# A two-layer trunk: attention hand-overs and row spreads by transposes, dt folded into the mixers' decay matrices

### What is the reference?

```python
def ssd_scan(x, dt, a, bm, cm, h0):            # once forward, once on flipped tokens
    xd = chunks(x * dt[..., None])
    a_cs = cumsum(dt * a)                       # within a chunk
    decay = where(causal, exp(a_cs_i - a_cs_j), 0)
    y = einsum('bhcls,bcshp->bclhp', einsum('bclhn,bcshn->bhcls', cm, bm) * decay, xd)
    st = einsum('bclhn,bhcl,bclhp->bchpn', bm, exp(a_end - a_cs), xd)
    ...                                         # states run over the chunks, then
    y = y + einsum('bclhn,cbhpn,bhcl->bclhp', cm, h_in, exp(a_cs))

def na_latent(h, P, o, k_ctx, v_ctx):           # 4 query blocks per head, 256 local and 128 context keys
    p = softmax(concat([q @ k_loc * scale + bias, q @ k_ctx * scale]))
    return (p_loc @ v_loc + p_ctx @ v_ctx) @ P['na_w_out'][o]

def rmsnorm(x, g):                              # five times
    return x * rsqrt(mean(x * x) + EPS) * g
```

### What was edited?

Five parts. (1) Spreads: the matmuls against the identity in `norm_spread` become transposes; in attention DVE now writes the reciprocals 64 times over (`rsum` as 128x128 per block, one buffer in place of two), and one transpose per block takes the place of two matmuls. (2) Start of attention: the scores of block 0 go between the halves of the last query tile, its `scored` ahead of the last query's take-over, its `probs` ahead of the last split, and POOL makes the first bias tables ahead of four low splits. (3) End of attention: ACT issues the stores of keys and values before the blocks, and the first three of eight chunks of x are loaded back on their own once the scores are taken. (4) Mixer: dt is multiplied into the decay matrices, forward and backward are added, and one unweighted copy of x takes the place of two weighted ones. (5) The count of DVE steps per mixer pair follows.

```diff
-                t.matmul(ps[:, bank + 1, 0:P], rinv_t[:, LC, 0:1].broadcast_to([P, P]), ident[:], start=True, stop=True
-                         ).then_inc(S["rinv_spread"], 1)
+                t.transpose(ps[:, bank + 1, 0:P], rinv_t[:, LC, 0:1].broadcast_to([P, P]), ident[:]).then_inc(S["rinv_spread"], 1)
...
-                    for r in range(4):
+                    for q in range(3):
                         for h in range(2):
                             hc = slice(64 * h, 64 * h + 64)
-                            lhs = xdw[:, r, n, hc] if r < 2 else hin[:, r - 2, n, hc]
-                            rhs = mbuf[:, 2 * h + r, cols] if r < 2 else cs[:, 2 * h + r - 2, cols]
+                            lhs = xdw[:, 0, n, hc] if q == 0 else hin[:, q - 1, n, hc]
+                            rhs = mbuf[:, 2 * h, cols] if q == 0 else cs[:, 2 * h + q - 1, cols]
...
-                for r in range(2):
-                    for h in range(2):
-                        mm = t.matmul(ps[64 * h:64 * h + 64, 4, 2 * P:3 * P], xdw[:, r, LC, 64 * h:64 * h + 64],
-                                      mbuf[:, 4, (2 * h + r) * P:(2 * h + r + 1) * P], start=(r == 0), stop=(r == 1))
+                for h in range(2):
+                    mm = t.matmul(ps[64 * h:64 * h + 64, 4, 2 * P:3 * P], xdw[:, 0, LC, 64 * h:64 * h + 64],
+                                  mbuf[:, 4, 2 * h * P:2 * h * P + P], start=True, stop=True)
...
                     def decayed(u):
                         dve.wait_ge(S["seg_exp"], 5 * j + u + 1)
-                        ins = tt(mbuf[:, u, :], mbuf[:, u, :], gm[:, u % 2, lat_cols], ALU.mult)
+                        for n in range(LC):
+                            cols = slice(n * P, n * P + P)
+                            ins = stt(mbuf[:, u, cols], mbuf[:, u, cols], colv[:, n, K_DT, u % 2, u // 2:u // 2 + 1], gm[:, u % 2, cols],
+                                      ALU.mult, ALU.mult)
+                        st.did(ins)
                         ins = tt(cs[:, u, :], cs[:, u, :], bc[:, 2 + g, LAT0:T], ALU.mult)
+                        if u % 2 == 1:
+                            st.wait()
+                            ins = tt(mbuf[:, u - 1, :], mbuf[:, u - 1, :], mbuf[:, u, :], ALU.add)
...
                         for r in range(2):
-                            weighted(K_DT, r, r, lo, hi, src)
-                            ins = weighted(K_END, r, 2 + r, lo, hi, src)
-                        return ins
+                            weighted(K_END, r, 1 + r, lo, hi, src)
+                        return v.tensor_copy(xdw[:, 0, lo:hi, :], src)
...
                     whole_tile(SLOT_QKV + part * C, i, s, TILE_QKV + part * C, 4, s,
+                               between=(lambda: scores(0)) if (part, i, s) == (2, 1, 3) else None)
...
                 for b in blocks:
-                    for h in range(2):
-                        out = ps[64 * h:64 * h + 64, 7 if ctx else 6, P if ctx else b * P:2 * P if ctx else b * P + P]
-                        mm = t.matmul(out, rsum[:, i % 2, b, h:h + 1].broadcast_to([P, 64]), ident[:], start=True, stop=True)
+                    out = ps[:, 7, P:2 * P] if ctx else ps[:, 6, b * P:b * P + P]
+                    mm = t.transpose(out, rsum[:, b, :], ident[:])
...
-                v.reciprocal(rsum[:, i % 2].rearrange("p b h -> p (b h)")[:, u0:u1], sums[:, 2 * NC * i + u0:2 * NC * i + u1]
-                             ).then_inc(S["sums_inverted"], 1)
+                v.reciprocal(rsum[:].rearrange("p b (h d) -> p (b h) d", h=2)[:, u0:u1, :],
+                             sums[:, 2 * NC * i + u0:2 * NC * i + u1].unsqueeze(2).broadcast_to([P, u1 - u0, 64])).then_inc(S["sums_inverted"], 1)
...
+            sp.wait_ge(S["scores_taken"], 2 * BLOCKS)
+            sp.dma_start(x[:, 0:EARLY * T], x_dram[:, 0:EARLY * T]).then_inc(S["x_early"], 16)
             sp.wait_ge(S["o_low"], C)
             sp.wait_ge(S["k_stored"], 32)
-            sp.dma_start(x[:], x_dram).then_inc(S["x_reloaded"], 16)
+            sp.dma_start(x[:, EARLY * T:C * T], x_dram[:, EARLY * T:C * T]).then_inc(S["x_reloaded"], 16)
...
             for m in range(C):
+                if m == EARLY:
+                    dve.wait_ge(S["x_reloaded"], 32)
                 residual(SLOT_NA + m + 1, m % 2, m, MODS + 2, 4 if m < C - 1 else None)
```

More of the change, by code:

```diff
@@ L44 @@
 BIG = 1e30
-MIX_STEPS = 10
+MIX_STEPS = 15
 FF = 2816
@@ L56 @@
 OWN = 3
+EARLY = 3
 UNITS = 2 * NC
@@ L237, in trunk @@
         cs = mix("cs", [P, 4, NLAT])
-        xdw = mix("xdw", [P, 4, NC, P])
+        xdw = mix("xdw", [P, 3, NC, P])
         hin = mix("hin", [P, 2, LC, P])
@@ L290, in trunk @@
         nmax = na("nmax", [P, 2, 2])
-        rsum = na("rsum", [P, 2, NC, 2])
+        rsum = na("rsum", [P, NC, P])
         win = na("win", [P, 2, ROWS, 48])
@@ L310, in trunk @@
             "squares_ready squares_used squares_summed roots_ready token_inverse rinv_spread scaled_ready rinv_ready pool_scaled act_high "
-            "act_ready x_spilled x_reloaded wdt_loaded wdt_ready dt_summed sc_ready sums_ready group_summed "
+            "act_ready x_spilled x_early x_reloaded wdt_loaded wdt_ready dt_summed sc_ready sums_ready group_summed "
             "group_ready prep_ready xtok_ready xtok_taken ctok_ready ctok_taken rows_ready rows_exp seg_ready "
@@ L566, in _, with bias_tables @@
             pool.wait_ge(S["x_spilled"], 32)
-            for s in range(4):
-                low(SLOT_NA, 0, s)
             pool.wait_ge(S["attn_copied"], 1)
-            for i in range(C):
+            def bias_tables(i):
                 for hh in range(2):
@@ L580, in _ @@
                     last.then_inc(S["bias_ready"], 1)
+            bias_tables(0)
+            for s in range(4):
+                low(SLOT_NA, 0, s)
+            for i in range(1, C):
+                bias_tables(i)
             with pool.Fori(0, NA_SLOTS // 4) as i:
@@ L656, in norm_spread @@
                 pe.wait_ge(S["token_inverse"], n + 1)
-                t.matmul(ps[:, bank + 1, 0:P], rinv_t[:, LC, 0:1].broadcast_to([P, P]), ident[:], start=True, stop=True
-                         ).then_inc(S["rinv_spread"], 1)
+                t.transpose(ps[:, bank + 1, 0:P], rinv_t[:, LC, 0:1].broadcast_to([P, P]), ident[:]).then_inc(S["rinv_spread"], 1)
                 for q in range(LC):
-                    mm = t.matmul(ps[:, bank, q * P:q * P + P], rinv_t[:, q, 0:1].broadcast_to([P, P]), ident[:], start=True, stop=True)
+                    mm = t.transpose(ps[:, bank, q * P:q * P + P], rinv_t[:, q, 0:1].broadcast_to([P, P]), ident[:])
                 mm.then_inc(S["rinv_spread"], 1)
@@ L823, in mixer_pair @@
                 for n in range(LC - 1):
-                    mm = t.matmul(ps[:, 4, n * P:n * P + P], btok[:, n, :], xdw[:, 2, n, :], start=True, stop=True)
+                    mm = t.matmul(ps[:, 4, n * P:n * P + P], btok[:, n, :], xdw[:, 1, n, :], start=True, stop=True)
                 mm.then_inc(S["hf_ready"], 1)
@@ L831, in mixer_pair @@
                 for n in range(LC - 1):
-                    mm = t.matmul(ps[:, 4, n * P:n * P + P], btok[:, n + 1, :], xdw[:, 3, n + 1, :], start=True, stop=True)
+                    mm = t.matmul(ps[:, 4, n * P:n * P + P], btok[:, n + 1, :], xdw[:, 2, n + 1, :], start=True, stop=True)
                 mm.then_inc(S["hb_ready"], 1)
@@ L850, in mixer_pair @@
                     cols = slice(n * P, n * P + P)
-                    for r in range(4):
+                    for q in range(3):
                         for h in range(2):
                             hc = slice(64 * h, 64 * h + 64)
-                            lhs = xdw[:, r, n, hc] if r < 2 else hin[:, r - 2, n, hc]
-                            rhs = mbuf[:, 2 * h + r, cols] if r < 2 else cs[:, 2 * h + r - 2, cols]
-                            mm = t.matmul(ps[64 * h:64 * h + 64, 6, cols], lhs, rhs, start=(r == 0), stop=(r == 3))
+                            lhs = xdw[:, 0, n, hc] if q == 0 else hin[:, q - 1, n, hc]
+                            rhs = mbuf[:, 2 * h, cols] if q == 0 else cs[:, 2 * h + q - 1, cols]
+                            mm = t.matmul(ps[64 * h:64 * h + 64, 6, cols], lhs, rhs, start=(q == 0), stop=(q == 2))
                 mm.then_inc(S["y_ready"], 1)
@@ L862, in mixer_pair @@
                 for r in range(2):
-                    t.matmul(ps[:, 4, r * P:r * P + P], xdw[:, 2 + r, LC, :], btok[:, LC, :], start=True, stop=True)
-                for r in range(2):
-                    for h in range(2):
-                        mm = t.matmul(ps[64 * h:64 * h + 64, 4, 2 * P:3 * P], xdw[:, r, LC, 64 * h:64 * h + 64],
-                                      mbuf[:, 4, (2 * h + r) * P:(2 * h + r + 1) * P], start=(r == 0), stop=(r == 1))
+                    t.matmul(ps[:, 4, r * P:r * P + P], xdw[:, 1 + r, LC, :], btok[:, LC, :], start=True, stop=True)
+                for h in range(2):
```

(80 more changed lines are left out.)

### What did one profiled run look like?

One profiled execution on the slowest core, in us unless ns is written; L12 is line 12 of the kernel. 1 busy time (PEld: TensorE's weight loads), 2 busy tenths in 40 slices (PEclk: granted clock), 3 DMA queues, 4 the chain that ended last, 5 costly groups with the idle time before them and its releaser, 6 DMA issues.

```text
span 1975.4 us, 35433 instructions
## 1 busy us (share of the span) xinstructions
PE 1906.4 (97%) x13585; PEld 1822.9 (92%) x13585; DVE 1011.7 (51%) x1899; ACT 672.3 (34%) x1021; POOL 631.0 (32%) x309
## 2 busy tenths in 40 slices
PE   5998999999999999999999999989999999999997
PEld 3997888888899999999999999977799999999997
DVE  5646666677632655403554253557556553135543
ACT  4443222323423344312333321137534343223332
POOL 1222222222132233343334433333132333433342
PEclk8899999999999999999999999989999999999998
DMA  8224444444444122222222432211232222222221
GB/s 322 70 71 154 142 140 140 152 139 159 154 150 126 54 85 64 67 74 84 74 66 60 142 99 79 67 45 32 85 100 58 73 77 60 83 76 74 62 67 73
DMA packets 272885, 192.48 MB, mean 97 GB/s; under 512 B 25371, under 2 KB 259223, under 8 KB 271271
## 3 DMA queue, kind: packets, MB, share of 16 engines
q1 hardware_dynamic: 267638, 182.81, 30.1%
q10 hardware_dynamic: 5168, 8.59, 1.2%
HBM read 181.31 MB, written 10.06 MB: 97 GB/s over the span
## 4 chain that ended last, share of the span: by engine, by line
PE 86%; DVE 6%; ACT 3%; issue 2%; DMA 1%; POOL 0%; SPq 0%; DVEq 0%; ACTq 0%; POOLq 0%
PE ps L607 25%; PE ps L611 25%; PE ps L608 25%; PE ps L679 2%; PE ps L856 1%; PE ps L1035 1%; PE ps L1015 1%; PE ps L1000 1%; DVE mbuf L1779 1%; DVE cs L1786 1%; DVE act_lo L1596 1%; ACT sp L1387 1%; DMA x<-x_spill 1%; PE ps L686 0%; DVE hin L1797 0%
## 5 line engine op out<-in xcount | busy, mean ns | idle before, releaser
L550 POOL TENSOR_TENSOR w_lo<-raw,w_hi 128x1024 fp32r<-128x1024 f32 x244 | 594.7, 2440 | 1254.1 <-ACT w_hi L1088 1254.1
L607 PE MATMUL ps<-act_hi,w_hi 128*128 128x322 f32 x2752 | 846.9, 315 | 7.5 <-DVE x L1878 3.0
L608 PE MATMUL ps<-act_lo,w_hi 128*128 128x322 f32 x2624 | 802.2, 312 | 0.0
L611 PE MATMUL ps<-act_hi,w_lo 128*128 128x322 f32 x2752 | 635.2, 312 | 0.0
L607 PEld LDWEIGHTS ps<-act_hi,w_hi 128*128 128x128 f32 x2752 | 524.7, 191 | 21.8 <-issue 16.2
L608 PEld LDWEIGHTS ps<-act_lo,w_hi 128*128 128x128 f32 x2624 | 497.8, 190 | 0.0
L611 PEld LDWEIGHTS ps<-act_hi,w_lo 128*128 128x128 f32 x2752 | 465.4, 189 | 0.0
L1088 ACT ACTIVATE w_hi<-raw 128x1024 fp32r<-128x1024 f32 x244 | 256.1, 1051 | 371.8 <-PE ps L611 328.1
L607 PE MATMUL ps<-f_hi,w_hi 128*128 128x322 f32 x704 | 214.2, 311 | 0.0
L608 PE MATMUL ps<-f_lo,w_hi 128*128 128x322 f32 x704 | 213.7, 310 | 0.0
L1878 DVE SCALAR_TENSOR_TENSOR x<-ps,mod,x 128x128 f32 (+1 forms) x144 | 54.4, 433 | 265.5 <-PE ps L611 264.9
(11 more groups left out here) (293 smaller groups left out, 1951.9 us busy)
## 6 DMA issues: line engine op xcount, KB each, us to landing
ada<-in_ada_w SPq DMA_DIRECT2D x40, 1024.0 KB, 5.6
raw<-in_ssd_w_in SPq DMA_DIRECT2D x44, 512.0 KB, 3.8
raw<-in_ffn_w_gate SPq DMA_DIRECT2D x44, 512.0 KB, 3.7
raw<-in_ffn_w_up SPq DMA_DIRECT2D x44, 512.0 KB, 3.7
raw<-in_ffn_w_down SPq DMA_DIRECT2D x32, 384.0 KB, 3.0
raw<-in_na_w_qkv SPq DMA_DIRECT2D x24, 512.0 KB, 3.7
raw<-in_ffn_w_down SPq DMA_DIRECT2D x32, 320.0 KB, 2.8
first<-in_ada_w SPq DMA_DIRECT2D x8, 1024.0 KB, 13.1
```

The lines of the kernel that those rows point to most:

```text
L550: g.tensor_tensor(w_lo[:, s], raw[:, s % RAW], w_hi[:, s], ALU.subtract).then_inc(S["low_split"], 1)
L607: t.matmul(out, hi, chunk_of(src_hi, k0 + k, cols), start=start, stop=False)
L608: t.matmul(out, hi, chunk_of(src_lo, k0 + k, cols), start=False, stop=False)
L611: mm = t.matmul(ps[:, 2 * tset + h, 0:HALF], lo, chunk_of(src_hi, k0 + k, cols), start=False, stop=stop)
```

### How fast was the old version?

| profiled execution | |
|---|---|
| its own time, span of the trace | 1977.16 us, 1975.4 us |
| busy: PE, DVE, ACT, POOL | 1906.4 (97%), 1011.7 (51%), 672.3 (34%), 631.0 (32%) us |
| chain that ended last | PE 86%, DVE 6%, ACT 3%, issue 2%, DMA 1% |
| 1312.0 to 1320.0 us (first attention blocks) | PE busy 6.04 us, granted clock 0.50 |
| 1352.4 to 1363.5 us (one attention head pair) | PE busy 10.47, DVE busy 8.43, ACT busy 7.80 of 11.10 us |
| 200.0 to 244.0 us (one mixer head pair) | PE busy 43.36, DVE busy 30.12 of 44.00 us |
| x reload after attention (chain) | 1424.91 to 1434.82 us |

### Faster or slower?

The kernel now needs 0.74% more time.

The changed kernel takes 1989.63 us (1988.60 to 1991.01, four runs) against 1974.80 us beside it: a ratio of 1.0074, interval 1.0059 to 1.0089, so some 14.8 us slower. The profiled execution took 1990.08 us with a span of 1988.4 us.

A forecast was written before the change was run, and what follows sets the result against it. The prediction took PE, busy 97% of the span, to bound the kernel almost everywhere the change touches. Gains of 17 us against 19 us for the reciprocal gave +2 us: 1977 us, range 1962 to 1990.

The forecast's parts named there:

- 17 us of gains: Attention's start and end, mixers and norm spreads: together claimed to save 7, 3, 5 and about 2 us.
- 19 us that the new reciprocal would cost: Attention's head pairs: each about 2.4 us longer, cheaper spreads included, over eight pairs.
- The mixers: Mixer pairs: fewer output and context products save PE 9.6 us over eight; DVE's added work leaves 5 counted.
- The start of attention: PE's 5.7 us wait for the first block's minimum nearly vanishes, with most of the clock 0.50 stretch: 7 us.
- PE's wait of 3.0 us for the x reload: End of attention: PE's wait for the residual behind the x reload should nearly vanish, 3 us gained.
- The norm spreads' 2 us: Norms: four matmuls take 0.89 us, four transposes 0.44; 25 such spreads save about 2 us.
- The reciprocal's length: DVE in attention: at 6.3 ns a column, 512 and 128 columns take 3.4 and 0.95 us per pair.
- What a pair loses to DVE: Attention: PE's spread waits behind the long reciprocal, next scores behind DVE's backlog; each pair about 2.4 us longer.
- a stretch of 11.1 us: Length taken for an attention head pair: DVE busy 8.43 us, about 2.7 us free, so 12.4 us no longer fit.
- the strongest way to slower: PE's attention stalls lower its granted clock and the mixers' DVE chain eats its whole saving: about 1992 us; slower overall 0.39.

### Why was the prediction right in its parts and 13 us short in its sum?

The forecast was 1977 us, no real change, with slower as the likeliest single outcome (0.39); measured were 1989.63 us, 0.4 us inside the upper end of the range. The forecast set 17 us of gains against 19 us that the new reciprocal would cost in attention, where it inverts the row sums of each of eight head pairs. The main cause of the outcome is this reciprocal, of 512 and 128 columns a pair in place of 8 and 2: with it and its spread undone the same kernel took 1961.55 us, 15.2 us faster than before, and with it alone put into the kernel before, that took 26.1 us longer.

**The other parts were forecast to gain 17 us; they gained 15.2.** The terms were off in both directions, and that their sum came out near is in part luck. The mixers were counted at 5 us, on the thought that DVE's narrower operations would eat half of PE's saving. They ate less: a mixer pair went from 43.92 to 42.88 us, though DVE's busy time in 44 us rose from 30.1 to 33.1. Eight times 1.04 us would be 8.3; from the first pair's output products to the sums of the next norm the traces show 323.29 us before and 316.44 us after, 6.8 us less. The start of attention was counted at 7 us and gave about 4. From the norm ahead of the attention layer's projections to the first latent reciprocal (the one over the four latent blocks of a pair) it takes 195.07 us before and 191.05 us after (lines of before, then of after):

```profile
1131.33 1.01 PE ps L650 x10
1326.40 0.19 DVE L2060 RECIPROCAL rsum<-sums 128x8 f32<-128x8 f32 x1
...
1123.68 1.01 PE ps L659 x10
1314.73 3.34 DVE L2084 RECIPROCAL rsum<-sums 128x512 f32<-128x512 f32 x1
```

PE still waits there 1.1 us for the last query tile to be taken over and 1.7 us for a minimum, and the granted clock is again 0.50, from 1307 to 1309 us. PE's wait of 3.0 us for the x reload went as forecast. The norm spreads' 2 us were not isolated; one norm's five spreads take 1.28 us of PE in the trace before and 0.71 us in the trace after.

**The reciprocal's length was right.** From 193 ns for 8 columns and 1153 ns for 160, the slope of 6.3 ns a column gave 3.4 and 0.95 us; measured were 3.34 and 0.94. In a run that inverted the 8 and 2 columns and wrote the result out with a copy, the copies of the same shapes took 0.61 and 0.23 us, 1.0 ns a column, so the width matters six times more for this operation than for a copy. The Trainium skill, in "VectorE: DVE Perf Modes", section "First, the fixed hardware budget", describes the reciprocal as an iterative divide with a repeat count. The trace agrees with that: 6.25 ns for a column that is inverted, 1.0 ns for one that is copied.

**What a pair loses to DVE was right too, from a wrong row.** The forecast was 2.4 us a pair. With 18 throw-away transposes put into PE's wait, so that the clock stayed at 1.00, a pair took 15.2 us, as pairs at that clock do without them (15.22 and 15.20 us in two other traces), against 12.87 us with the narrow reciprocal and the old spreads: 2.3 us. Over the whole kernel that made 16.8 us (from 15.2 us faster than before to 1.6 us slower), where the forecast had counted 19. But the forecast called a stretch of 11.1 us a head pair, a stretch that had been cut by eye. The reciprocals of the kernel before repeat every 12.87 us, and in that time DVE was busy 9.16 us: 3.7 us were free, not 2.7. The new work of 4.0 us would nearly have fitted by that count. It did not matter, because free time summed over a pair is not what decides: PE's spread stands directly behind the long reciprocal and waits for it, in the changed kernel 15.5 us in eight pairs. That part of the argument, one pair followed step by step, carried the number.

**The step that failed is the sum: it held nothing for the granted clock.** The forecast named it, as the strongest way to slower: PE's stalls pull its clock down, then about 1992 us. It stood there as an outside case, tied to the mixers losing their whole saving; the clock came true and the mixers did not, so that the time came near 1992 is not that case confirmed. In one pair of the trace, from 1346.67 to 1363.94 us, PE ran at 1.2 GHz for 6.6 us behind its wait of about 2 us for the reciprocal. Of seven pairs three had a mean clock of 0.80 or 0.81 and took 17.3 to 17.8 us, two had 0.89 and two 1.00, these at 14.5 and 15.2 us. Putting the 18 transposes into the wait, with DVE's work unchanged, brought the kernel from 14.8 us above the kernel before to 1.6 us above it. So of the 30 us that the wide reciprocal costs in the changed kernel, measured from the version with a narrow one and the old spreads, about 17 are the longer work at full clock and about 13 the clock, each give or take about 4 us by the intervals of the ratios. With that the outcome adds up: 15.2 us gained, 16.8 and 13.2 lost, 14.8 us slower. The traces bear out the 16.8 better than the 13.2. Seven pairs take 90.10 us with the narrow reciprocal, 105.70 with the wide one at full clock and 113.79 in the changed kernel; the stretch from the last latent reciprocal to the sums of the next norm takes 70.62, 71.86 and 73.10 us. That gives 16.8 us for the work and 9.3 us for the clock in attention and just behind it. The rest of the 13 is not pinned down: 2.0 us lie in the traces behind that norm, in lines that both versions share, and the two times of the kernel before differ by 2 us.

The trace of the kernel before had shown the price: behind a wait of 5.7 us at the start of attention the granted clock was 0.50 from 1312 to 1320 us. The forecast counted its removal as a gain and did not count the same effect behind its own new waits. That not every such wait lowers the clock (two of seven pairs kept 1.00) is in the trace; what decides it was not tried.

### What carries over to other kernels?

Cost an operation by its slope from two sizes before widening it: invert the few numbers first, and spread the result with a copy or a matmul. When a change puts a new wait in front of PE, price the work behind the wait at the lower clock as well, and give that price a place in the sum. Take the length of a repeating stretch from one instruction's successive starts, not from windows cut by eye.

### What did the runs show of the hardware that was not expected?

A wait of PE as short as 1.9 us was followed by 6.6 us at granted clock 0.50, where the 3 us around the wait itself, 1347 to 1350 us, stand at 1.00; in two of seven pairs, with a wait of the same kind, the clock stayed at 1.00. And more work on PE, 18 transposes in each of eight waits, made the changed kernel 0.7% shorter (ratio to the kernel before 1.0005 in place of 1.0074), with the clock at 1.00 over the seven pairs. A quarter fewer output products in the mixers, with 10% more DVE time in the stretch, showed up nearly in full in a pair: 1.04 us of the 1.10 us that left PE's chain.
